# Retention stage of a two-layer mixer on eight cores: the variance matmul placed ahead of the wait for the next masked scores, and four preparations placed in the norm stage

## The diff under test

TensorE's `variance(y - 1)` is called before the waits for the mask product and the normalised pair, and no longer after the window's matmuls. The DMAs of the initial state and the rotation tables are issued between the end of the start stage and the end of norm1. GpSimd clears `KTp` and `Sbf` in the same place; `Vp` is cleared where it was.

```diff
-        def sp_ret(q, e, l, g, R, seg0, nseg):
+        def sp_ret_in(q, e, l, g, R, seg0, nseg):
             ntok = nseg * SEGT
             if g == 0:
                 for d in range(2):
                     e.dma_start(out=R.S0[:, d, :], in_=s0ret_d[l, d])...
                 for i in range(2):
                     e.dma_start(out=R.rope[i][:], in_=rope_d[i, ...])...
+
+        def sp_ret(q, e, l, g, R, seg0, nseg):
             for n in range(nseg):
...
                 stage_end(q, e, "sp", l, g, "start")
+                sp_ret_in(q, e, l, g, B.ret, seg0, nseg)
                 stage_end(q, e, "sp", l, g, "norm1")
                 sp_ret(q, e, l, g, B.ret, seg0, nseg)
...
                 if w % 3 == 2 and w // 3 < len(late):
                     pe_ada(q, e, 1 if (l, g) == (0, 1) else l, late[w // 3])
+                if s2 == 0 and y > 0:
+                    variance(y - 1)
                 q.wait_ge(*at("dve_rA", *K, w))
...
-                if s2 == 0 and y > 0:
-                    variance(y - 1)
             variance(3 * ntb - 1)
...
         def pool_ret(q, e, l, g, R, nseg):
-            e.memset(ap=R.KTp[:], constant=0.0)
             e.memset(ap=R.Vp[:], constant=0.0)
-            if g == 0:
-                e.memset(ap=R.Sbf[:], constant=0.0)
             e.drain().then_inc(*tick("pool_zero", *K))
...
                 stage_end(q, e, "pool", l, g, "start")
+                e.memset(ap=B.ret.KTp[:], constant=0.0)
+                if g == 0:
+                    e.memset(ap=B.ret.Sbf[:], constant=0.0)
                 stage_end(q, e, "pool", l, g, "norm1")
```

## The program it belongs to

```python
q, k = rope_2d(q, rows, cols), rope_2d(k, rows, cols)      # latent tokens
o, rf, rb = bidir_scan(q, k, v, v, la_f, la_b, s0_f, s0_b) # intra-chunk scores * decay mask, plus state part
mu  = jnp.mean(o, axis=-1, keepdims=True)
var = jnp.mean(jnp.square(o - mu), axis=-1, keepdims=True)
o   = (o - mu) * lax.rsqrt(var + EPS)
y_ret = o * ret_norm_g * silu(g)
```

## Baseline

| what | value |
|---|---|
| time, median of 3 runs | 2168.26 us (2166.73 to 2169.29) |
| profiled execution, its own time | 2165.73 us |
| its span on the slowest core | 2164.2 us (other cores from 2160.9) |
| busy: PE, DVE, ACT, POOL | 1485.2, 1234.1, 901.9, 389.3 us |
| retention, layer 0, g = 0 and g = 1 | 106.6 to 225.0, 750.6 to 822.3 us |
| retention, layer 1, g = 0 and g = 1 | 1149.5 to 1264.0, 1791.4 to 1839.9 us |

### Its profile

One profiled execution on the slowest core, in us unless ns is written; L12 is line 12 of the kernel. 1 busy time (PEld: TensorE's weight loads), 2 busy tenths in 40 slices (PEclk: granted clock), 3 DMA queues, 4 the chain that ended last, 5 costly groups with the idle time before them and its releaser, 6 DMA issues.

```text
span 2164.2 us, 30337 instructions; the slowest of 8 cores (2160.9 to 2164.2 us)
## 1 busy us (share of the span) xinstructions
PE 1485.2 (69%) x10290; PEld 960.6 (44%) x10338; DVE 1234.1 (57%) x1902; ACT 901.9 (42%) x1518; POOL 389.3 (18%) x412
## 2 busy tenths in 40 slices
PE   0177754669998766459947666467799886646993
PEld 0044342328884343228614334333688433423850
DVE  1276457847992133658637654874799313474943
ACT  1432553445550244445334246433655115634523
POOL 2043005610000120420003400371000002050000
PEclk9897676889999886679978778688899998867996
DMA  9457301073324292039634520005441533106853
GB/s 203 79 85 124 53 10 37 1 117 69 59 55 83 53 149 40 20 61 169 108 61 77 98 49 11 27 11 88 81 74 33 93 64 61 20 16 98 138 101 116
DMA packets 49094, 156.57 MB, mean 72 GB/s; under 512 B 14000, under 2 KB 22064, under 8 KB 39728
## 3 DMA queue, kind: packets, MB, share of 16 engines
q0 software_dynamic: 27360, 130.67, 36.2%
q1 hardware_dynamic: 21584, 23.96, 3.6%
HBM read 271.88 MB, written 13.39 MB: 132 GB/s over the span
## 4 chain that ended last, share of the span: by engine, by line
PE 32%; DVE 27%; issue 18%; ACT 8%; POOL 5%; POOLq 4%; DMA 4%; DVEq 1%; ACTq 0%; another core or an unknown queue 0%; SPq 0%; PEldq 0%
PE psd L796 11%; DVE uacc L1454 8%; PE psd L763 4%; POOLq L383 4%; DVE actT L1444 4%; PE psd L682 3%; DVE cacc L1319 3%; PE psd L498 3%; DMA wbuf<-wpk 3%; POOL X L1517 2%; POOL Vss L1511 2%; PE psd L623 2%; PE psd L526 2%; DVE tmpx L1113 2%; PE psd L781 1%
## 5 line engine op out<-in xcount | busy, mean ns | idle before, releaser
L781 PE MATMUL psd<-h2T,wbuf 128*128 128x258 bf16 x4224 | 480.3, 275 | 46.6 <-DVE h2T L1244 46.6
L781 PEld LDWEIGHTS psd<-h2T,wbuf 128*128 128x128 bf16 x4224 | 409.9, 98 | 117.2 <-issue 55.2
L373 POOL DMA_DIRECT2D wbuf<-wpk x172 | 92.1, 539 | 1340.6 <-PE psd L781 512.2
L796 PE MATMUL psd<-actT,wbuf 128*128 128x512 bf16 x1032 | 234.9, 389 | 22.4 <-DVE actT L1444 16.1
L1397 DVE SCALAR_TENSOR_TENSOR xT<-psd,modT,xT 128x512 f32<-128x512 f32 x96 | 72.1, 751 | 284.2 <-PE psd L796 199.4
L1456 DVE SCALAR_TENSOR_TENSOR uacc<-psd,pk,uacc 128x512 f32<-128x512 f32 x264 | 198.2, 751 | 27.8 <-DVE uacc L1454 0.5
L1098 ACT ACTIVATE uacc<-psd,pk 128x512 f32<-128x512 f32 x264 | 195.2, 767 | 40.9 <-PE psd L781 40.1
L1454 DVE SCALAR_TENSOR_TENSOR uacc<-psd,pk,uacc 128x512 f32<-128x512 f32 x264 | 196.3, 744 | 24.9 <-ACT uacc L1098 24.9
L796 PEld LDWEIGHTS psd<-actT,wbuf 128*128 128x128 bf16 x1056 | 105.4, 100 | 151.0 <-issue 32.4
L1086 ACT ACTIVATE uacc<-uacc 128x512 f32<-128x512 f32 x132 | 83.2, 630 | 192.9 <-DVE uacc L1456 192.9
L1319 DVE SCALAR_TENSOR_TENSOR cacc<-psd,pk,cacc 128x512 f32<-128x512 f32 x126 | 92.7, 746 | 91.4 <-ACT cacc L993 82.2
(11 more groups left out here) (203 smaller groups left out, 2191.5 us busy)
## 6 DMA issues: line engine op xcount, KB each, us to landing
wbuf<-wpk POOLq DMA_DIRECT2D x72, 1024.0 KB, 14.9
wbuf<-wpk POOLq DMA_DIRECT2D x32, 704.0 KB, 8.8
wbuf<-wpk POOLq DMA_DIRECT2D x24, 768.0 KB, 6.9
wbuf<-wpk POOLq DMA_DIRECT2D x32, 256.0 KB, 4.2
yT<-yo SPq DMA_DIRECT2D x24, 256.0 KB, 2.1
o_ssd<-Sst SPq DMA_DIRECT2D x24, 192.0 KB, 1.9
xT<-xT SPq DMA_DIRECT2D x8, 512.0 KB, 30.6
wbuf<-wpk POOLq DMA_DIRECT2D x8, 512.0 KB, 7.3
```

The source lines that it names most:

```text
L781: ins = e.matmul(out=pair(pd[u % 4])[:, s2, 0:258], lhsT=wv[:, kc, j * 128:(j + 1) * 128], rhs=B.h2T[:, kc, 2 * p + s2, :], start=(kc == 0 ...
L796: ins = e.matmul(out=ps[i % 7][:, :], lhsT=wv[:, kc, :], rhs=B.actT[:, kc, tb * 512:(tb + 1) * 512], start=(kc == 0), stop=(kc == 21))
```

## On the chip

The edit saved 0.62% of the run time.

The changed kernel takes 2155.74 us (median), the kernel before 2168.78 us in the same comparison: a ratio of 0.9938 with a 95% interval of 0.9918 to 0.9957, so 0.4 to 0.8% faster. The profiled execution has a span of 2154.5 us on its slowest core (core 3; the others from 2139.1), against 2164.2 us on core 6 before.

What follows compares the result with a forecast made beforehand. No engine was full: the order of TensorE's queue bound the retention loop, which would then become TensorE's. Loops and tables, 4.5 + 1.2 + 5 + 2 = 12.7 us, gave 2155.5 us, between 2147 and 2163 us.

Steps and rivals of the forecast that it cites:

- The sum: Whole kernel: 4.5 + 1.2 + 5 + 2 = 12.7 us saved, so 2155.5 us.
- The mechanism: Retention loop: the last pair's variance waits behind the next window's matmuls; in front, VectorE's 2.61 us wait vanishes.
- that group's loop: Layer 1, g = 0, retention loop: about 4.5 us saved, 1 to 1.5 us of each middle pair.
- the step that made the loop TensorE's: Retention loop: TensorE idled only 1.08 us before a window's matmuls, more in other pairs, so it then bounds the loop.
- The second group of layer 1: Layer 1, g = 1, retention loop: 1.2 us saved, with three pairs and only one in the middle.
- The tables: q, k, v projection: VectorE's first rotation waited 5.31 us, some 2 us projection's own; 2.5 us saved per layer, 5 together.
- The clears: Cleared keys and states: worth nothing by themselves, GpSimd's clears being over before anyone read them.
- Layer 0: Layer 0 retention loops: GpSimd's drain after late weight loads ends the stages; 2 us saved for g = 0, nothing for g = 1.
- The way to a slower kernel that was named: Retention loops: TensorE stands before an unready square, about 1 us in each of 18 pairs, giving some 2174 us; slower 0.03.

## Looking back

### Why the prediction was right

**The sum.** The forecast was 2155.5 us, 12.7 us under the kernel before; measured were 2155.74 us and a ratio of 0.9938 (0.9918 to 0.9957), which is 13.4 us (9.3 to 17.8). The mechanism was right, but agreement to a few tenths of a microsecond is luck: the interval is far wider, one term was 1.3 us too small and two were 0.5 us too large.

**The main cause is the order of TensorE's queue.** Before, the variance of a pair stood behind the next window's matmuls, which waited for VectorE's mask product; the inverse root that VectorE needs before its next products so came late, and the loop ran in a ring. The forecast said that with the variance in front the inverse root would be made while VectorE masks. With the variance's place changed alone, and nothing else, the kernel ran at 0.9948 of the time before (0.9934 to 0.9961), 11.3 us less, and the four retention loops together shrank by 11.5 us, 6.3 us of it in layer 1's first group (of four segments; the second has two). In the whole change ScalarE's wait for the variance in that loop went from 4.53 to 0.78 us, and VectorE's for the inverse root from 2.61 to 0.58 us.

**Where a term was mis-sized.** For that group's loop the forecast was 4.5 us, on the ground that the loop would become TensorE's and save 1 to 1.5 us in each of its four middle pairs; it was 5.84 us with the whole change. VectorE's mask products, on the slowest core before (from 1226.81 us) and after (from 1220.97 us):

```profile
1226.81 2.36 DVE L1227 TENSOR_TENSOR Am<-psd,rmask 128x1024 bf16<-128x1024 f32 x2 [0.44 <-PE psd L541]
...
1233.79 2.35 DVE L1227 TENSOR_TENSOR Am<-psd,rmask 128x1024 bf16<-128x1024 f32 x2
...
1240.59 2.34 DVE L1227 TENSOR_TENSOR Am<-psd,rmask 128x1024 bf16<-128x1024 f32 x2
...
1247.05 2.35 DVE L1227 TENSOR_TENSOR Am<-psd,rmask 128x1024 bf16<-128x1024 f32 x2
...
1253.52 2.35 DVE L1227 TENSOR_TENSOR Am<-psd,rmask 128x1024 bf16<-128x1024 f32 x2
```

```profile
1220.97 2.36 DVE L1230 TENSOR_TENSOR Am<-psd,rmask 128x1024 bf16<-128x1024 f32 x2 [0.44 <-PE psd L544]
...
1227.30 2.35 DVE L1230 TENSOR_TENSOR Am<-psd,rmask 128x1024 bf16<-128x1024 f32 x2
...
1232.48 1.21 DVE L1230 TENSOR_TENSOR Am<-psd,rmask 128x1024 bf16<-128x1024 f32 x1
...
1237.86 2.35 DVE L1230 TENSOR_TENSOR Am<-psd,rmask 128x1024 bf16<-128x1024 f32 x2
...
1242.25 2.35 DVE L1230 TENSOR_TENSOR Am<-psd,rmask 128x1024 bf16<-128x1024 f32 x2
```

The pairs started 6.98, 6.80, 6.46 and 6.47 us apart before and 6.33, 5.18, 5.38 and 4.39 us after, so a pair saved 0.65 to 2.1 us; at the median of the eight cores the four distances together fell by 5.2 us. Another 0.8 us came behind the last pair's mask products, on the way to the next stage (10.41 us before, 9.58 us after), for which the sum had no term. What failed is the step that made the loop TensorE's. TensorE still stands idle in the middle (1.93, 0.20 and 1.17 us before a window's products with V). The chain of waits runs through GpSimd's scaled queries in one pair (1230.36 to 1237.29 us), and in the shortest one VectorE's own work (2.35 us of products and 1.4 us of normalising) fills most of the 4.39 us.

**The granted clock is a small part of it.** Four score matmuls took 1.06 us in the slower parts of both loops and 0.60 us in the faster ones, the lower of TensorE's levels, 1.2 GHz, and the upper, 2.4 GHz. They dropped to the lower one after TensorE had stood still, for 4.30 us before and for 1.93 us after. In this loop the granted clock was 0.72 to 0.83 on the eight cores before, with a median of 0.77, and 0.80 to 0.94 after, with a median of 0.80. Two cores at 0.80, before (core 2) and after (core 0); behind the stretch and its length comes TensorE's busy time, and the granted clock behind GpSimd's column:

```profile
1221.96:1261.83 39.87, 22.44 (x191) 15.74 (x191) 23.38 (x28) 12.43 (x19) 8.08 (x7) 0.80 0.41 77
```

```profile
1211.41:1245.79 34.38, 20.91 (x190) 14.52 (x191) 24.27 (x27) 12.66 (x19) 8.23 (x7) 0.80 0.44 84
```

At the same granted clock the loop took 5.49 us less, so the order of the queue carries nearly all of the 5.84 us. The clock does count in single pairs: before, the third of the distances above was 6.46 us on the four cores whose scores ran at 1.06 us there, and 5.63 us on the two whose scores ran at 0.60 us.

**The second group of layer 1.** Its loop was put at 1.2 us, because only one of its three pairs stands in the middle, and gave 1.15 us. That the number fits is in part luck: the distance between the last two pairs fell by 0.45 us alone (6.53 to 6.08), and 0.70 us came behind the last pair's mask products (9.56 to 8.86), which had no term.

**The tables.** The forecast was 5 us for the two layers, since VectorE's first rotation waited for their DMA for some time that the projection did not hide. With the table and state loads moved alone the kernel ran at 0.9977 (0.9966 to 0.9987), 5.0 us less, and in the changed kernel q, k and v took 2.40 and 2.13 us less. VectorE now waits 3.23 us for the first chunk of the projection, in place of 5.31 us for the tables. So the projection's own share of the old wait was 3.23 us and not the "some 2 us" of the forecast, and the tables cost 2.1 us of it and not 3.3. The 2.5 us taken for each layer followed from neither, but came close.

**The clears.** They were said to be worth nothing, since GpSimd was through with them before anyone read the keys, and moved alone they left 0.9994 (0.9984 to 1.0004).

**Layer 0.** It was expected to give back less of its loop because weight loads and GpSimd's drain end the stage: 2 us and nothing, against 1.46 and 0.28 us. The cause named was right in its main part. Between the second pair's and the last pair's mask products the first group's loop became 5.3 us shorter, much as in layer 1, but from there to the next stage it took 3.8 us more (12.69 us before, 16.52 us after). GpSimd issues the load of the last modulation weights only after the scaled queries of segments 2 and 3, at 199.89 us; it lands 10.71 us later, and only the matmul that uses it frees the slot of the last load, whose drain ends the stage. With that one load issued ahead of the scaled queries the same loop took 36.40 us in place of 41.44 us, and the kernel 0.9914 of the time before. The drain alone is not the limit, then, though it costs 7.43 us even there. It ends some 0.5 us after the last load, of 768 KB, has landed: in the changed kernel that load was issued at 212.27 us and took 8.8 us, and the drain was over at 221.64 us; with the modulation load moved it was issued at 208.41 us and took 6.9 us, and the drain was over at 215.82 us.

**The way to a slower kernel that was named** did occur in its first half: TensorE does stand in front of a square that isn't ready, 0.51 to 1.34 us in layer 1's loop. It cost nothing to speak of, since the mask product it would have waited for next was not ready either (1.93 and 0.20 us more in the same pairs). The 2174 us given for it do not come out of its own numbers: 18 pairs of about 1 us, less 5 us for the tables, are 13 us more, some 2181 us.

**What stays open.** The three parts of the change alone (variance, tables, clears) add up to 17.6 us (11.3, 5.0 and 1.3) and the whole gave 13.4 us; the intervals allow both to be the same. In layer 1's second group q, k, v and the chunk states took 2.47 us longer after the change, at the median of cores: five of eight cores had the longer form, against two before, three with the variance alone and four with the clears alone. The projection's first 24 matmuls took 5.40 us there on a core with the short form, at a granted clock of 0.75, and 6.93 us on one with the long, at 0.58; in all these runs the short form goes with 0.74 or 0.75 and the long with 0.57 to 0.63. So the 2.47 us go with TensorE's clock, some 1.5 us of them in these 24 matmuls alone; whether the change makes the lower level more likely there is open. The mid stage of layer 0 has two lengths as well, some 123 and 125 us: two of eight cores had the shorter before, five after, and five also with the clears alone (2.18 us less at the median), which change nothing next to it. It is no gain of the change that these runs show.

### What to carry to other kernels

In an engine's queue, put a small instruction whose input is ready in front of one that waits for another engine: what it costs is its own wait, what it returns is the start of another engine's chain, and that chain may be what the waiting instruction hangs on. Before counting a gain in a loop, look at what else ends its stage: the loop's pairs came 5.2 and 5.3 us closer together in the two layers, but the stage became 5.84 us shorter where the loop ended it and 1.46 us where a weight load did that had queued behind other work of the engine that issues it. Loads whose place in memory is free early can be issued ahead of a barrier (5.0 us here), but clears that were already over before their first reader bring nothing.

### What the runs showed of the hardware that was not expected

VectorE's product of normaliser and gate, which reads two tiles in SBUF and takes 0.69 us, took 2.14 us in one pair of the changed loop. The timeline shows GpSimd's scaled queries starting 0.05 us before it (1230.36 and 1230.41 us); four of them take 6.92 us:

```profile
1230.36 6.92 POOL L1496 TENSOR_TENSOR Qs<-QT,rdec 128x768 bf16<-128x768 bf16 x4 [12.67 <-PE psd L576]
1230.41 2.14 DVE L1223 TENSOR_TENSOR ycT<-rrstd,SG 128x512 bf16<-128x512 f32 x1
...
1237.25 0.69 DVE L1223 TENSOR_TENSOR ycT<-rrstd,SG 128x512 bf16<-128x512 f32 x1
```

The first of the four took 1.65 us and ended at 1232.01 us; VectorE's product ended 0.54 us after it, and the second of the four, which started in between, took 2.09 us. In the kernel before the two meet as well: there VectorE's product starts later, 0.51 us ahead of the end of GpSimd's, takes 1.06 us (at 1239.61 us) and ends 0.55 us after it. There too a product in the state update, 0.56 us alone, took 4.30 us beside three of GpSimd's and ended 0.42 us after the third:

```profile
1205.81 4.30 DVE L1208 TENSOR_TENSOR Sin<-Sin,rcd 128x384 f32<-128x384 f32 x1 [8.55 <-ACT KVs L895]
```

The mask products beside the four in the changed loop, which read one tile in PSUM and one in SBUF, kept their length (1.21 and 1.22 us). GpSimd's clears, moved into the norm, cost VectorE's products there nothing, though these read two SBUF tiles. In layer 0 of the changed kernel a clear ran beside the first three of eight products, and the eight took as long as the next eight:

```profile
84.46 2.66 POOL L1541 MEMSET Sbf<- 128x3072 bf16 x1
...
85.83 4.91 DVE L1116 TENSOR_TENSOR tmpx<-xT,rstd 128x512 f32<-128x512 f32 x8 [6.51 <-ACT rstd L819]
...
99.01 4.91 DVE L1116 TENSOR_TENSOR tmpx<-xT,rstd 128x512 f32<-128x512 f32 x8 [8.28 <-ACT rstd L819]
```

The Trainium skill's page "SBUF — State Buffer", section "Who interferes with whom", says that a VectorE instruction with two SBUF inputs contends with a GpSimd instruction that reads SBUF and not with one that only writes it. The Trainium skill's same page, section "Summary: rules for kernel authors", adds that the one issued second is blocked fully until the first is through. The traces agree with both: by 2.14 us, 0.54 us of them after GpSimd's end, against 0.69 us alone, and by the 4.91 us with and without a clear.
